# Mixer: level scores ahead of the modulation chunks, and another order at layer 1's entry

**Profile.** The page is one execution under the profiler, slowest core; times in us unless marked ns, Lnnn a source line. Parts: engine busy times, 40 slices in busy tenths (PEclk is TensorE's granted clock), DMA queues, the critical chain, the costliest instruction groups (busy, mean ns, idle before and its releaser), DMA issues.

```text
span 2075.8 us, 22628 instructions
## 1 busy us (share of the span) xinstructions
PE 1702.4 (82%) x7898; PEld 814.7 (39%) x7898; DVE 509.7 (25%) x1144; ACT 450.2 (22%) x880; POOL 214.4 (10%) x366
## 2 busy tenths in 40 slices
PE   5999878799978978978883799787888787888783
PEld 2444444447333333323331464454633233333331
DVE  1001356648001110101015401563510000011014
ACT  2312235532211111111112411343111111111111
POOL 0000300000111111111110000200011111111110
PEclk9999888699999998989997899889899999999996
DMA  9212463124699999999968122544599999999963
GB/s 344 84 41 81 163 230 136 73 112 185 254 410 369 403 417 417 381 419 403 415 269 336 38 77 81 203 163 185 215 375 416 414 403 410 405 394 365 416 266 142
DMA packets 144217, 566.28 MB, mean 273 GB/s; under 512 B 25178, under 2 KB 25892, under 8 KB 108708
## 3 DMA queue, kind: packets, MB, share of 16 engines
q1 hardware_dynamic: 121684, 524.61, 63.9%
q0 software_dynamic: 22464, 40.94, 5.3%
q10 hardware_dynamic: 16, 0.00, 0.0%
HBM read 614.72 MB, written 41.99 MB: 316 GB/s over the span
## 4 chain that ended last, share of the span: by engine, by line
PE 55%; DMA 29%; DVE 7%; issue 4%; ACT 3%; SPq 2%; POOL 0%; POOLq 0%; DVEq 0%; ACTq 0%
DMA wreg<-in_w_exp_up 25%; PE bank L870 18%; PE bank L445 8%; PE bank L451 7%; PE bank L731 4%; PE bank L891 4%; PE bank L414 2%; SPq L1019 2%; PE bank L760 1%; DVE areg L1882 1%; PE bank L858 1%; DMA wreg<-in_w_mod 1%; PE bank L610 1%; DMA wreg<-in_w_in 1%; PE bank L430 1%
## 5 line engine op out<-in xcount | busy, mean ns | idle before, releaser
L870 PE MATMUL bank<-wreg,hreg 128*64 128x512 f32 x1152 | 284.9, 651 | 80.7 <-DMA wreg<-in_w_exp_up 78.2
L870 PE MATMUL bank<-qkreg,hreg 128*64 128x512 f32 x576 | 277.9, 639 | 57.4 <-issue 57.3
L870 PE MATMUL bank<-vreg,hreg 128*64 128x512 f32 x576 | 278.5, 640 | 0.0
L1837 DVE TENSOR_TENSOR tmp<-tmp,bank 128x256 f32<-128x256 f32 x72 | 30.3, 421 | 697.4 <-ACT tmp L1368 697.4
L870 PEld LDWEIGHTS bank<-wreg,hreg 128*64 128x64 f32 x1152 | 94.0, 150 | 268.5 <-issue 268.5
L870 PEld LDWEIGHTS bank<-qkreg,hreg 128*64 128x64 f32 x576 | 82.5, 147 | 233.1 <-issue 232.4
L1368 ACT ACTIVATE tmp<-bank 128x256 f32<-128x256 f32 x72 | 27.7, 385 | 651.3 <-PE bank L870 651.3
L445 PE MATMUL bank<-hreg,wreg 128*128 128x512 f32 (+2 forms) x416 | 159.8, 543 | 0.0
L451 PE MATMUL bank<-wreg,hreg 128*128 128x512 f32 (+1 forms) x384 | 156.8, 568 | 1.3 <-DMA wreg<-in_w_in 1.3
L891 PE MATMUL bank<-wreg,tmp 128*64 128x512 f32 x576 | 131.5, 597 | 24.0 <-issue 22.8
L891 PE MATMUL bank<-qkreg,tmp 128*64 128x512 f32 x288 | 130.3, 595 | 24.3 <-issue 24.3
(11 more groups left out here) (271 smaller groups left out, 1798.6 us busy)
## 6 DMA issues: line engine op xcount, KB each, us to landing
wreg<-in_w_exp_gate SPq DMA_DIRECT2D x72, 1024.0 KB
wreg<-in_w_exp_up SPq DMA_DIRECT2D x72, 1024.0 KB
wreg<-in_w_exp_down SPq DMA_DIRECT2D x72, 1024.0 KB
wreg<-in_w_mod SPq DMA_DIRECT2D x22, 2048.0 KB, 9.0
qkreg<-in_w_exp_gate SPq DMA_DIRECT2D x36, 1024.0 KB
qkreg<-in_w_exp_up SPq DMA_DIRECT2D x36, 1024.0 KB
qkreg<-in_w_exp_down SPq DMA_DIRECT2D x36, 1024.0 KB
vreg<-in_w_exp_gate SPq DMA_DIRECT2D x36, 1024.0 KB
```

Of the source, the lines that this page charges most:

```text
L870: last = mm(bank[2 + h][i * SLOTS:(i + 1) * SLOTS, :].rearrange("p (a n) -> p a n", a=2), xT[:, k, i * SLOTS:(i + 1) * SLOTS], w[i][:, :, ...
L1837: TT(hidb, silub, bank[2 + h][:, 2 * P:4 * P], ALU.mult).then_inc(sem(f"hidden{l}"), 1)
```

**Starting point.**

- median of 3 runs (lowest, highest): 2085.88 us (2078.51, 2086.11)
- profiled execution: time, span: 2077.62 us, 2075.8 us
- TensorE busy: 1702.4 us, 82%
- VectorE busy: 509.7 us, 25%
- ScalarE busy: 450.2 us, 22%
- GpSimd busy: 214.4 us, 10%
- mean granted TensorE clock: 0.911
- chain that ended last: PE 55%, DMA 29%, DVE 7%, issue 4%, ACT 3%
- of that chain, L445, L451, L414, L610, L430: 8%, 7%, 2%, 1%, 1%
- load of a `w_mod` chunk, 2048 KB: median 9.0 us from issue to landing

**Computes.**

```python
for layer in range(DEPTH):
    need_ctx = layer < DEPTH - 1
    mod_l = (cond_l @ w_mod[layer] + b_mod[layer])[:, None, :]
    mod_c = cond_c @ w_mod[layer] + b_mod[layer]
    ...
    hl = modulate(rms_norm(x, g_pre_mix[layer]), sh1_l, sc1_l)
    hc = modulate(rms_norm(h_ctx, g_pre_mix[layer]), sh1_c, sc1_c)
    m_l, m_c = token_mixers(hl, hc, w_in[layer], w_out[layer], ...)
    x = x + gt1_l * rms_norm(m_l, g_post_mix[layer])
    hl2 = modulate(rms_norm(x, g_pre_ffn[layer]), sh2_l, sc2_l)
    ...
    f = moe_ffn(tokens, w_router[layer], ...)
    x = x + gt2_l * rms_norm(f[:bsz * seq].reshape(bsz, seq, d), g_post_ffn[layer])
```

```python
b = jnp.cumsum(ac, axis=2)
decay = jnp.where(lower, jnp.exp(b_i - b_j), 0.0)
att = jnp.einsum('bhik,bhjk,bhijk->bhij', qc, kc, decay)
```

**Modification.** In `mod_step` the turning of the chunk before comes ahead of a chunk's own rows, and in the level loop and at the cross part the whole `mod_step` comes behind the scores. ScalarE copies a chunk ahead of a retention head's exponentials and not behind them. At layer 1's entry a tile's values follow its own turning, and the retention queries, which read the latent tiles only, follow tile 1's values, into a bank of another pool; ScalarE there reads the values of tile t-2 before it modulates tile t. Layer 0's entry stays as it was. The rest of the diff, not shown, gives both layers one semaphore for `lnz`, `ret_dist`, `ret_D` and `ret_E` each, with counts that run on, in place of one for each layer.

```diff
@@ -416,10 +416,10 @@
 
                 def mod_step(kind, at):
 
+                    if work_ahead(l, kind, at):
+                        mod_turned(*work_ahead(l, kind, at))
                     if work_at(l, kind, at):
                         mod_rows(l, *work_at(l, kind, at))
-                    if work_ahead(l, kind, at):
-                        mod_turned(*work_ahead(l, kind, at))
 
                 def mod_turned(n, i):
 
@@ -439,8 +439,8 @@
                             mod_turned(0, i - 1)
                     mod_turned(0, len(BOOT_MODS) - 1)
 
-                def project_T(w, col, n, key, cols=TOK):
-                    b = bank_of(pe, key)
+                def project_T(w, col, n, key, cols=TOK, pool="g"):
+                    b = bank_of(pe, key, pool)
                     for k in range(KO):
                         last = mm(b[0:n, 0:cols], w[:, k, col:col + n], hT[:, k, 0:cols], start=(k == 0), stop=(k == KO - 1))
                     done(last, key)
@@ -470,9 +470,14 @@
                         for i in range(4):
                             last = tr(b[:, i * P:(i + 1) * P], xn[:, :, half * 4 + i], ident)
                         done(last, ("t1", l, t, half))
-                    if t:
+                    if l:
+                        first_values(t)
+                        if t == nt - 1:
+                            project_T(w_first, 0, P, ("qk", l, RQ), ntok, "l")
+                    elif t:
                         first_values(t - 1)
-                first_values(TILES - 1)
+                if l == 0:
+                    first_values(TILES - 1)
 
                 def rope(n):
 
@@ -485,7 +490,8 @@
                     w = (loaded(pe, l, ("in", l, i)) if i else slot[0])[:, 0:KO * width].rearrange("p (k n) -> p k n", k=KO)
                     if i < 2:
 
-                        project_T(w, 0, P, ("qk", l, 2 * i), ntok)
+                        if i or l == 0:
+                            project_T(w, 0, P, ("qk", l, 2 * i), ntok)
                         project_T(w, P, P, ("qk", l, 2 * i + 1))
                         for t in range(TILES if i else 0):
                             project(w, 2 * P, t, ("v", l, i, t), 512 if t < nt else 256)
@@ -543,13 +549,12 @@
                     done(last, ("S", l, p))
                 NL = len(LEVELS) + 1
                 for v in range(NL):
-                    mod_step("level", v)
                     pe.wait_ge(sem(f"gla_qk{l}"), v + 1)
                     buf = QKb[v % 2]
                     gla_scores(v, lambda r, t: buf[r, 0, t * P:(t + 1) * P],
                                lambda r, t: buf[r, 1, t * P:(t + 1) * P], own if v < NL - 1 else other)
-
-                mod_step("cross", 0)
+                    mod_step("level", v)
+
                 pe.wait_ge(sem(f"gla_qk{l}"), NL + 1)
                 buf = QKb[NL % 2]
                 bs = [bank_of(pe, ("gs", l, "x", h)) for h in range(4)]
@@ -561,6 +566,7 @@
                                       buf[r, 0, d * SEQ:(d + 1) * SEQ], start=(d == 0), stop=(d == 1))
                             if kt == 1 and d == 1:
                                 done(last, ("gs", l, "x", h))
+                mod_step("cross", 0)
                 for h in range(4):
                     taken(pe, ("gs", l, NL - 2, h))
                     taken(pe, ("gs", l, NL - 1, h))
@@ -1118,8 +1124,10 @@
                     copy(vv[:, i, t, 0:256], b[:, 0:256], key)
 
                 def enter_tile(l, t):
+                    if l and t >= 2:
+                        read_v(l, 0, t - 2)
                     enter(l, t)
-                    if t >= 2:
+                    if l == 0 and t >= 2:
                         read_v(l, 0, t - 2)
                     if t == TILES - 1:
                         read_v(l, 0, t - 1)
@@ -1213,22 +1221,22 @@
                 dist = const("dist")
                 if l == 0:
                     late(act)
-                act.wait_ge(sem(f"ret_dist{l}"), 1)
+                act.wait_ge(sem("ret_dist"), l + 1)
                 product(act, ("gs", l, "x", 3))
                 for h in range(4):
                     if h == 1:
                         read_outT(1)
                         for t in range(nt):
                             copy(mix[:, t, 256:512], product(act, ("og", l, t))[:, 0:256], ("og", l, t))
+                    mod_copy(*work_ahead(l, "head", h))
                     if h >= 1:
-                        act.wait_ge(sem(f"ret_D{l}"), h)
+                        act.wait_ge(sem("ret_D"), 4 * l + h)
                     lgf, lgb, nlb, c256f, c256b = (retc[:, (l * 5 + a) * 4 + h:(l * 5 + a) * 4 + h + 1] for a in range(5))
                     E4 = tmp[:, 2048:4096].rearrange("p (n a) -> p n a", n=4)
                     A(E4[:, 0, :], tmp[:, 0:512], ACT.Exp, scale=lgf)
                     A(E4[:, 1, :], tmp[:, 512:1024], ACT.Exp, scale=lgb)
                     A(E4[:, 2, :], dist, ACT.Exp, scale=lgf, bias=c256f)
-                    A(E4[:, 3, :], dist, ACT.Exp, scale=nlb, bias=c256b).then_inc(sem(f"ret_E{l}"), 1)
-                    mod_copy(*work_ahead(l, "head", h))
+                    A(E4[:, 3, :], dist, ACT.Exp, scale=nlb, bias=c256b).then_inc(sem("ret_E"), 1)
                 mod_copy(*work_at(l, "head", 3))
                 read_outT(0)
                 for t in range(nt):
```

More of the change, by code:

```diff
@@ L1158, in _ @@
                 chain(A(lnz, lnz, ACT.Exp, scale=-1.0))
-                A(lnz, lnz, ACT.Ln, bias=1.0).then_inc(sem(f"lnz{l}"), 1)
+                A(lnz, lnz, ACT.Ln, bias=1.0).then_inc(sem("lnz"), 1)
                 for t in range(TILES):
@@ L1505, in _ @@
                     key = ("z", l, t)
-                    dve.wait_ge(sem(f"lnz{l}"), 1)
+                    dve.wait_ge(sem("lnz"), l + 1)
                     b = product(dve, key)
@@ L1561, in _ @@
                 TS(tmp[:, 0:512], dist, 0.0, None, ALU.max)
-                TS(tmp[:, 512:1024], dist, -1.0, 0.0, ALU.mult, ALU.max).then_inc(sem(f"ret_dist{l}"), 1)
+                TS(tmp[:, 512:1024], dist, -1.0, 0.0, ALU.mult, ALU.max).then_inc(sem("ret_dist"), 1)
                 D4 = tmp[:, 1024:2048].rearrange("p (a n q) -> p a n q", a=2, n=2)
@@ L1565, in _ @@
                 for h in range(4):
-                    dve.wait_ge(sem(f"ret_E{l}"), h + 1)
+                    dve.wait_ge(sem("ret_E"), 4 * l + h + 1)
                     if h:
@@ L1574, in _ @@
                     link(TT(D4[:, :, 1, :], E4[:, 0], E4[:, 1], ALU.add))
-                    dve.sem_inc(sem(f"ret_D{l}"), 1)
+                    dve.sem_inc(sem("ret_D"), 1)
                     if h == 0:
```

**Forecast.** TensorE's program order was taken to set the end in all three places; gains of 6.5 + 1.5 + 3 = 11 us, less 2 us for new waits, gave 2085.9 - 9 = 2077 us, range 2068 to 2085.

**Effect.** The edit hardly moved the run time (+0.42%).

| | before | changed |
|---|---|---|
| median of 17 runs each | 2079.89 us | 2088.83 us |
| lowest, highest | 2069.92, 2086.11 | 2086.89, 2094.75 |
| ratio to the kernel before | | 1.0042, 95% interval 1.0028 to 1.0056 |
| profiled execution: time, span | 2077.62, 2075.8 | 2089.44, 2087.6 |

What follows compares the result with a forecast made beforehand.

Steps and rivals of the forecast that it cites:

- The step that failed: Layer 1's levels: cross rows fill TensorE's 3.2 us wait for copies, less 1.92 us for the first rows; gain 1.5 us.
- the premise that TensorE's program order sets the end: Layer 0's levels, layer 1's levels and entry: the chain of waits runs through TensorE, with short waits for loads and VectorE.
- The 2 us that were taken off for new waits: Whole kernel: allowance of 2 us for new waits, set against the summed gain of 11 us.
- The strongest way to a loss: Layer 0's chunk loads end on the path some 10 us later, layer 1's tile 3 slips; 2089 us, slower given 0.05.
- Layer 0's levels: Cross scores and copies done while TensorE awaits the last load, leaving 3.64 us of rows behind it; gain 6.5 us.
- The delay of the first load: Layer 0's levels: first chunk's rows free their slot some 11 us later; the level without a chunk was expected to absorb it.
- the slower case: Slots freed so late that layer 0's loads end on the path some 10 us later; 2089 us, slower given 0.05.
- The entry: Layer 1's entry: one tile's values and the queries move ahead of the last turning; 3 us left after losses.
- 7.3 moved ahead: Layer 1's entry: one tile's values (3.8 us) and the queries (3.5 us) leave the stretch behind the last tile's turning.
- 3 lost to ScalarE: Layer 1's entry: the last tile's values must now wait for ScalarE, about 3 us.
- the delay of that tile: Layer 1's entry: the queries may delay tile 2 and, through ScalarE, tile 3, by 1 us.
- half of 7.62: Layer 1's entry: of two tiles' values behind the last turning, 7.62 us, one tile's (3.8 us) move ahead.

**Why the prediction was wrong.**

It forecast 2077 us, 9 us of gain on 2085.9; measured were 2088.83 us, a ratio of 1.0042, some 9 us slower.

**The main cause.** In the level loop the change put a chunk's rows behind its level's scores on TensorE and left ScalarE's program as it was, where the copy of that chunk stands ahead of the next exponential. In layer 1 the copy now waited for rows of 3.64 us, the exponential waited for the copy, VectorE for the exponential (3.7, 3.7 and 5.3 us), and TensorE for VectorE. Layer 1's stretch from the first level's scores to the outputs grew from 29.5 to 37.7 us (unchanged code took 27.3 us in another execution). With the copy one exponential later in ScalarE's program and nothing else altered, it took 27.2 us and the whole kernel went from 1.0042 to 0.9956 of the time before. TensorE's clock enlarged the loss: in that pair 4.6 us of the 10.5 were idle time and 5.9 us TensorE's own rows, run at a granted clock of 0.66 in place of 0.84.

The Trainium skill, "PSUM — Partial Sum Buffer", section "Engine vs sequencer instructions", says that the queues of ScalarE, VectorE and GpSimd are strictly first in, first out. The traces agree: with the copy held for 4.8 to 7.0 us, the exponential started 0.85 us after the copy did, never ahead of it.

**The step that failed** was that layer 1's levels would give back 1.5 us, because the last rows fill TensorE's wait of 3.2 us. That wait did fall, to 0.6 us. The step rested on the premise that TensorE's program order sets the end; it counted only TensorE's waits and didn't ask which engine waits for the rows that move back. The 2 us that were taken off for new waits stood against 12.7 us of holds, and the stretch lost 8.2 us in place of gaining 1.5. Even with the copy moved, this stretch took 27.2 and 27.1 us, a gain of 0.1 to 2.4 us on the two executions with the old order. The strongest way to a loss was named as late loads in layer 0 and a late tile at the entry (2089 us). That this is the time measured is luck: layer 0's levels gained, and so did the entry.

**Layer 0's levels** were to give back 6.5 us, because the last chunk's load at 282 us ended the path. They gave 3.2 us with the change as made and 5.2 and 6.2 us in the two kernels with the later copy (49.3 and 48.3 us against 54.5; unchanged code took 56.0 in another execution). That the scores can be done ahead of the last rows was right. But in the changed kernel the end was no longer the load: the last rows started at 287.04 us with their load there, and VectorE's copies ended the stretch 1.51 us behind them. With ScalarE's copies moved in the levels and in the retention heads, the picture was the forecast one: the last rows waited for their load until 284.93 us, took 1.92 us, and the outputs followed at once. That load landed 46.4 us behind the first scores, before 44.4 us. The delay of the first load did not cost what the slower case said.

**The entry** was to give 3 us and gave 1.1 to 1.6 us in the five traces that have it, and no measurable gain alone (0.9984, 0.9963 to 1.0006). From the last tile's turning to the keys' rotation it gave 3.5 us (19.5 to 16.0), where 4.3 were forecast (7.3 moved ahead, 3 lost to ScalarE). The term that was sized worst is the delay of that tile, forecast at 1 us and measured at 2.1: tile 0's values, run as soon as the tile was modulated, took 9.55 us against 8.37 and held up tile 1's turning, and the queries held up tile 2's. The last values took 5.48 us, where half of 7.62 was counted, with TensorE idle for 2.30 us ahead of them.

**The retention heads** were not in the sum, which puts the change there at nothing without a reason. ScalarE's copies ahead of the exponentials cost 2.2 us in layer 1's heads: with them put back behind, the stretch fell from 29.3 to 27.1 us, and beside the later copy in the levels from 25.9 to 23.7. In layer 0's heads putting them back gained nothing (33.1 against 33.2 us), as TensorE fills that stretch. The changed kernel's 33.2 us against 27.7 follow TensorE's clock, and unchanged code took 32.4 us in another execution; whether the new order of turning and rows has a part in the lower clock is not shown.

**What to carry to other kernels.**

Before moving work back on one engine, find who reads its product and what stands behind that reader in the reader's program; then try the reader further back too. Here TensorE's new order paid only once ScalarE's copy had moved along: the same order on TensorE took 1.0042 of the time before with the copy in its old place and 0.9956 with it one exponential later. A forecast from one engine's timeline can be right about its waits and wrong about the path; write the chain out over all the engines (rows, copy, exponential, product, next scores).

**What the runs showed of the hardware.**

Layer 0's heads, from the first retention scores to the outputs, follow TensorE's granted clock. Length (us) times clock is nearly one number over six profiled executions, one of each kernel; all of layer 0 in the last is the code of the kernel before:

```
kernel                        length   clock   product
before                          27.7    0.82      22.7
changed                         33.2    0.66      21.9
heads' copies put back          33.1    0.67      22.2
levels' copies one later        40.1    0.54      21.7
both of these edits             36.6    0.60      22.0
only the entry's new order      32.4    0.68      22.0
```

A stretch that TensorE fills thus differed by 12 us between these executions, and by 5 us with the same code, as its clock lay between its two levels of 1.2 and 2.4 GHz (a clock of 0.54 is nearly all at the lower). A chunk's rows show the two directly: 1.92 us and 3.64 us. The Trainium skill, "TensorE: Matmul & The Clock Gate", section "What's actually happening", says that activity of the engine releases the throttle and that throttled is its resting state. Layer 1's levels agree (0.66 with long waits, 0.84 without them). Layer 0's heads don't fit it as plainly, since TensorE's busy time there was the whole stretch at every clock from 0.54 to 0.82; what held the clock down in them was not settled by these runs.
